# The NSA values and 48 narrow columns of a layer as one product of 304 moving columns

**Trace summary.** How to read it: one execution, slowest core, us unless ns; L and a number is a source line. 1 busy time by engine, 2 the same in 40 slices (tenths; PEclk the granted TensorE clock), 3 DMA queues, 4 the chain that set the end, 5 groups by cost and what they waited for, 6 DMA issues and landing times.

```text
span 1695.1 us, 23436 instructions
## 1 busy us (share of the span) xinstructions
PE 1649.9 (97%) x9552; PEld 1235.8 (73%) x9552; DVE 929.3 (55%) x1574; ACT 712.3 (42%) x1065; POOL 155.4 (9%) x140
## 2 busy tenths in 40 slices
PE   8999999988998999999999999999999999999998
PEld 7986434443444389888788888889979878888886
DVE  6684111211111177756579787436756567978744
ACT  4563111111111146645546465323654464555532
POOL 0011000000000012323200000000223310000000
PEclk9999999999999999999999999999999999999999
DMA  8358999999999975444454544546543455445552
GB/s 332 138 223 350 417 414 410 429 428 430 428 429 424 417 278 195 171 162 154 155 201 149 196 169 185 205 149 249 210 163 113 162 174 186 187 155 193 199 208 87
DMA packets 45056, 420.50 MB, mean 248 GB/s; under 512 B 4128, under 2 KB 11936, under 8 KB 18592
## 3 DMA queue, kind: packets, MB, share of 16 engines
q1 hardware_dynamic: 44960, 419.14, 63.1%
HBM read 417.26 MB, written 1.87 MB: 247 GB/s over the span
## 4 chain that ended last, share of the span: by engine, by line
PE 88%; DMA 8%; DVE 1%; issue 1%; ACT 0%; SPq 0%; POOL 0%; POOLq 0%; DVEq 0%; ACTq 0%
PE bank L1387 9%; PE bank L2110 7%; PE bank L1661 6%; DMA work_mem<-in_w 6%; PE bank L1659 5%; PE bank L1660 5%; PE bank L1685 5%; PE bank L1686 5%; PE bank L1691 5%; PE bank L1413 4%; PE bank L2119 4%; PE bank L1588 3%; PE bank L1595 3%; PE bank L1589 3%; DMA wring<-in_w 3%; PE bank L1068 1%
## 5 line engine op out<-in xcount | busy, mean ns | idle before, releaser
L3279 DVE TENSOR_TENSOR w_lo<-wring,w_hi 128x2048 fp32r<-128x2048 f32 x84 | 192.0, 2290 | 110.0 <-ACT w_hi L2442 110.0
L2442 ACT ACTIVATE w_hi_early<-wring 128x2048 fp32r<-128x2048 f32 x82 | 157.0, 1916 | 208.3 <-PE bank L1691 122.0
L2442 ACT ACTIVATE w_hi<-wring 128x2048 fp32r<-128x2048 f32 x84 | 161.0, 1917 | 191.8 <-PE bank L1660 91.8
L3279 DVE TENSOR_TENSOR w_lo<-wring,w_hi_early 128x2048 fp32r<-128x2048 f32 x82 | 197.9, 2416 | 43.8 <-ACT w_hi_early L2442 43.6
L1387 PE MATMUL bank<-wring,gates_mem 128*64 128x512 f32 x720 | 163.2, 595 | 6.3 <-DMA wring<-in_w 6.2
L3193 DVE TENSOR_TENSOR gates_mem<-bank,gates_mem 128x512 f32<-128x512 f32 x32 | 22.1, 691 | 240.8 <-ACT gates_mem L2388 127.2
L1685 PE MATMUL bank<-w_hi_early,mixed 128*128 128x512 f32 x384 | 151.7, 395 | 0.0
L1686 PE MATMUL bank<-w_hi_early,mixed 128*128 128x512 f32 x384 | 149.7, 390 | 0.0
L2110 PE MATMUL bank<-mixed,w_hi 128*128 128x512 f32 x512 | 123.0, 391 | 0.0
L1387 PEld LDWEIGHTS bank<-wring,gates_mem 128*64 128x64 f32 x720 | 52.8, 137 | 94.9 <-issue 93.9
L2110 PEld LDWEIGHTS bank<-mixed,w_hi 128*128 128x128 f32 x512 | 94.0, 188 | 18.1
(11 more groups left out here) (566 smaller groups left out, 3118.2 us busy)
## 6 DMA issues: line engine op xcount, KB each, us to landing
wring<-in_w SPq DMA_DIRECT2D x154, 2048.0 KB, 8.7
work_mem<-in_w SPq DMA_DIRECT2D x32, 2048.0 KB, 17.0
gates_mem<-rel_skew SPq DMA_DIRECT2D x16, 512.0 KB, 8.9
wring<-in_w SPq DMA_DIRECT2D x5, 1024.0 KB, 10.0
work_mem<-in_w SPq DMA_DIRECT2D x2, 1024.0 KB, 15.6
work_mem<-in_w SPq DMA_DIRECT2D x4, 512.0 KB, 18.7
cst<-in_const SPq DMA_DIRECT2D x1, 1224.0 KB, 13.0
prm<-in_prm SPq DMA_DIRECT2D x3, 381.0 KB, 9.3
```

The source lines that it names most:

```text
L2442: act.activation(hi, w, ACT.Copy).then_inc(hi_ready, 2 if h == 1 else 1)
L3279: dve.tensor_tensor(lo, w, hi, ALU.subtract).then_inc(lo_ready, 2 if h == 1 else 1)
```

**Timings so far.**

| what | before |
|---|---|
| median of 3 runs | 1697.82 us |
| profiled execution: its own time, its span | 1696.86 us, 1695.1 us |
| PE (TensorE) busy | 1649.9 us, 97% |
| DVE, ACT busy | 929.3 us (55%), 712.3 us (42%) |
| granted clock, mean | 0.994 |
| one 256-column matmul, split weights (L1595) | 283 ns |
| one 512-column matmul, split weights (L1661) | 389 ns |
| idle of PE that the view of waits lists, 645 to 1165 us | 0.3 us |
| the same, 1188 us to the end | none |
| one split half, 2048 values a row: ACT L2442, DVE L3279 | 1.9 us, 2.3 us |
| copies of the gates, 128x32, a pair (L2525) | 0.43 us |

**Reference program.**

```python
def hybrid_layer(x, positions, norm_mix, w_in, ...):
    h = rms_norm(x, norm_mix)            # 256 x 1024
    proj = h @ w_in
    (nsa_q, nsa_kc, nsa_vc, nsa_ks, nsa_vs, nsa_kw, nsa_vw, nsa_g,   # vs, vw: 128 columns each; g: 24
     sb_q, sb_k, sb_v,
     gla_q, gla_k, gla_v, gla_a, gla_g,                              # gla_a: 16 (low rank)
     fox_q, fox_k, fox_v, fox_f,                                     # fox_f: 8
     gate_logits) = jnp.split(proj, offsets, axis=-1)
    y_nsa = nsa_mixer(...)               # uses sigmoid(nsa_g) per token and head
    y_sb, y_gla, y_fox = ...             # gla: log_sigmoid(gla_a @ w_alpha + b_alpha); fox: log_sigmoid(fox_f + b_f)
    ...
    x = x + mixed @ w_out
    return x + square(relu(rms_norm(x, norm_ff) @ w_ff1)) @ w_ff2
```

**Change tried.** The 304 used columns become one product with the tokens as output rows. Each half of the chunk is now half of k (4 of 8 pieces) with all 304 columns, so a half to be split has 1216 values in each row. `wide_tokens`, which already serves the wide fills, is called for both halves one behind the other, with a bank for each 128 tokens; the queries' rope products come behind both. The gates arrive with tokens on the partitions, and only the 16 low-rank columns have to be turned, by two transposes instead of the gates' two; these read what ScalarE copied from the banks. In ScalarE's list the split of the next chunk (`next_hi(4)`) stood behind the copies of the values and now stands ahead of the six copies (low rank, gates, values for each bank). TensorE waits for both banks to be read before the transposes.

```diff
@@ plan_layer
-                        ("nsa_v", 1), ("rope_q", 2), ("narrow", 1), ("hid", 1), ("nsa_f", 1)):
+                        ("nsa_v", TT), ("rope_q", 2), ("hid", 1), ("nsa_f", 1)):
@@ weight_half
-        if c in WIDE_CHUNKS or 26 <= c < 28:
+        if c == 3:
+            k, n, kts, cols = 8, 512, slice(4 * second, 4 * second + 4), slice(0, NSA_V_COLS)
+        elif c in WIDE_CHUNKS or 26 <= c < 28:
             k, n, kts, cols = 8, 512, slice(4 * second, 4 * second + 4), slice(0, 512)
@@ when the DMA of chunk 6 may overwrite the slot of chunk 3
-        uses = {0: ("nsa_k", 2), 1: ("nsa_q", 1), 2: ("hid", 0), 3: ("narrow", 0), 4: ("hid", 1), ...
+        uses = {0: ("nsa_k", 2), 1: ("nsa_q", 1), 2: ("hid", 0), 3: ("nsa_v", 1), 4: ("hid", 1), ...
@@ TensorE, wide_tokens (twice)
-                    out, rows = psum[j.bank][:, :], slice(i * P, (i + 1) * P)
+                    out, rows = psum[j.bank][:, 0:w[0].shape[2]], slice(i * P, (i + 1) * P)
@@ TensorE, the layer's list
-            split_tokens(layer["nsa_v"][0], half_ready(4), 0, S)
+            wide_tokens(layer["nsa_v"], high_half(4), 0, 4)
+            wide_tokens(layer["nsa_v"], high_half(5), 1, 5)
             for n in range(2):
                 rope_of("rope_q", n, [q_n[:, 2 * n + t, :] for t in range(2)])
-            w = half_ready(5)
-            j = layer["narrow"][0]
-            free(j, l)
-            for part, x_part in ((w[0], h_hi), (w[0], h_lo), (w[1], h_hi)):
-                for k in range(KT):
-                    mm = pe.matmul(psum[j.bank][:, 0:S], part[:, k, 0:P], x_part[:, k, :], ...)
-                if x_part is h_lo:
-                    mm.then_inc(half_used, 1)
-            mm.then_inc(bank_full[j.bank], 1)
             hid_cmp(1)
-            in_sbuf(layer["narrow"], l)
+            in_sbuf(layer["nsa_v"], l)
             j = layer["nsa_f"][0]
             free(j, l)
             for i in range(TT):
-                pe.transpose(psum[j.bank][:, 32 * i:32 * i + 32], narrow[:, i * P:(i + 1) * P], ident[0:32, 0:32])
-            pe.transpose(psum[j.bank][0:4 * KT, P:2 * P], at2["b_gate"], ident).then_inc(bank_full[j.bank], 1)
+                pe.transpose(psum[j.bank][0:GLA_RANK, i * P:(i + 1) * P], low_rank[:, i, :], ident)
+            pe.transpose(psum[j.bank][0:4 * KT, S:S + P], at2["b_gate"], ident).then_inc(bank_full[j.bank], 1)
@@ ScalarE
             hid_copy(0)
-            j = layer["nsa_v"][0]
-            full(j, l)
-            for i in range(TT):
-                ins = act.activation(v_n[:, i, :], psum[j.bank][:, i * S:(i + 1) * S], ACT.Copy, scale=in_rstd[:, i:i + 1])
-            ins.then_inc(bank_read[j.bank], 1)
             next_hi(4)
-            j = layer["narrow"][0]
-            full(j, l)
-            act.activation(narrow, psum[j.bank][0:32, 0:S], ACT.Copy)
-            act.activation(a_low, psum[j.bank][32:32 + GLA_RANK, 0:S], ACT.Copy).then_inc(bank_read[j.bank], 1)
+            for i, j in enumerate(layer["nsa_v"]):
+                full(j, l)
+                out, scale = psum[j.bank], in_rstd[:, i:i + 1]
+                act.activation(low_rank[:, i, :], out[:, S + 32:NSA_V_COLS], ACT.Copy, scale=scale)
+                act.activation(fg[:, i, :], out[:, S:S + 32], ACT.Copy, scale=scale)
+                act.activation(v_n[:, i, :], out[:, 0:S], ACT.Copy, scale=scale).then_inc(bank_read[j.bank], 1)
             next_hi(5)
             hid_copy(1)
-            full(layer["nsa_f"][0], l)
-            act.activation(bias_rows[0:4 * KT, :], psum[layer["nsa_f"][0].bank][0:4 * KT, P:2 * P], ACT.Copy)
-            for i in range(TT):
-                ins = act.activation(fg[:, i, :], psum[layer["nsa_f"][0].bank][:, 32 * i:32 * i + 32], ACT.Copy,
-                                     scale=in_rstd[:, i:i + 1])
-            ins.then_inc(bank_read[layer["nsa_f"][0].bank], 1)
+            j = layer["nsa_f"][0]
+            full(j, l)
+            act.activation(a_low, psum[j.bank][0:GLA_RANK, 0:S], ACT.Copy).then_inc(low_rank_ready, 1)
+            act.activation(bias_rows[0:4 * KT, :], psum[j.bank][0:4 * KT, S:S + P], ACT.Copy).then_inc(bank_read[j.bank], 1)
@@ VectorE
-            j = layer["narrow"][0]
-            dve.wait_ge(bank_read[j.bank], j.count(l))
-            dve.tensor_tensor(a_low, a_low, token_factor[0:GLA_RANK, :], ALU.mult).then_inc(low_rank_ready, 1)
-            j = layer["nsa_f"][0]
-            dve.wait_ge(bank_read[j.bank], j.count(l))
+            for j in layer["nsa_v"]:
+                dve.wait_ge(bank_read[j.bank], j.count(l))
```

More of the change, by code:

```diff
@@ L267 @@
 GATE_CHUNKS = (8, 9, 13, 17, 18, 19, 20, 21)
+NSA_V_COLS = S + 32 + GLA_RANK
 WIDE_CHUNKS = (7, 12, 15, 16) + GATE_CHUNKS
@@ L527, in program @@
     lf_fox, lse_fox = stat(16), stat(16)
-    narrow = gates_mem[0:32, 5376:5376 + S]
+    low_rank = view(gates_mem, 5376, TT, GLA_RANK)
     lf_twice = view(gates_mem, 4104, TT, 72)
@@ L845, in _ @@
         sp.end_ifs()
-        uses = {0: ("nsa_k", 2), 1: ("nsa_q", 1), 2: ("hid", 0), 3: ("narrow", 0), 4: ("hid", 1), 8: ("gates", 1), 9: ("gates", 3),
+        uses = {0: ("nsa_k", 2), 1: ("nsa_q", 1), 2: ("hid", 0), 3: ("nsa_v", 1), 4: ("hid", 1), 8: ("gates", 1), 9: ("gates", 3),
                 13: ("gates", 5)}
@@ L1661, in split_b @@
                 return pe.matmul(out, x[0][:, kt, rows], w[1][:, k, :], start=False, stop=last)
-            def split_tokens(j, w, first, cols, used=True):
-                free(j, l)
-                for i in range(TT):
-                    out, rows = psum[j.bank][:, i * cols:(i + 1) * cols], slice(i * P, (i + 1) * P)
-                    for k in range(KT):
-                        pe.matmul(out, h_hi[:, k, rows], w[0][:, k, first:first + cols], start=(k == 0), stop=False)
-                        mm = pe.matmul(out, h_lo[:, k, rows], w[0][:, k, first:first + cols], start=False, stop=False)
-                    if used and i == TT - 1:
-                        mm.then_inc(half_used, 1)
-                    for k in range(KT):
-                        mm = pe.matmul(out, h_hi[:, k, rows], w[1][:, k, first:first + cols], start=False, stop=(k == KT - 1))
-                mm.then_inc(bank_full[j.bank], 1)
             def wide_tokens(jobs, w, second, low):
@@ L1753, in _ @@
             hid_cmp(0)
-            split_tokens(layer["nsa_v"][0], half_ready(4), 0, S)
+            wide_tokens(layer["nsa_v"], high_half(4), 0, 4)
+            wide_tokens(layer["nsa_v"], high_half(5), 1, 5)
             for n in range(2):
                 rope_of("rope_q", n, [q_n[:, 2 * n + t, :] for t in range(2)])
-            w = half_ready(5)
-            j = layer["narrow"][0]
-            free(j, l)
-            for part, x_part in ((w[0], h_hi), (w[0], h_lo), (w[1], h_hi)):
-                for k in range(KT):
-                    mm = pe.matmul(psum[j.bank][:, 0:S], part[:, k, 0:P], x_part[:, k, :],
-                                   start=(x_part is h_hi and part is w[0] and k == 0), stop=(part is w[1] and k == KT - 1))
-                if x_part is h_lo:
-                    mm.then_inc(half_used, 1)
-            mm.then_inc(bank_full[j.bank], 1)
             hid_cmp(1)
-            in_sbuf(layer["narrow"], l)
+            in_sbuf(layer["nsa_v"], l)
             j = layer["nsa_f"][0]
@@ L2509, in _ @@
             hid_copy(0)
-            j = layer["nsa_v"][0]
-            full(j, l)
-            for i in range(TT):
-                ins = act.activation(v_n[:, i, :], psum[j.bank][:, i * S:(i + 1) * S], ACT.Copy, scale=in_rstd[:, i:i + 1])
-            ins.then_inc(bank_read[j.bank], 1)
-            next_hi(4)
-            j = layer["narrow"][0]
-            full(j, l)
-            act.activation(narrow, psum[j.bank][0:32, 0:S], ACT.Copy)
-            act.activation(a_low, psum[j.bank][32:32 + GLA_RANK, 0:S], ACT.Copy).then_inc(bank_read[j.bank], 1)
+            next_hi(4)
+            for i, j in enumerate(layer["nsa_v"]):
[4 more added lines that the diff above has]
+                act.activation(v_n[:, i, :], out[:, 0:S], ACT.Copy, scale=scale).then_inc(bank_read[j.bank], 1)
             next_hi(5)
             hid_copy(1)
-            full(layer["nsa_f"][0], l)
-            act.activation(bias_rows[0:4 * KT, :], psum[layer["nsa_f"][0].bank][0:4 * KT, P:2 * P], ACT.Copy)
-            for i in range(TT):
-                ins = act.activation(fg[:, i, :], psum[layer["nsa_f"][0].bank][:, 32 * i:32 * i + 32], ACT.Copy,
-                                     scale=in_rstd[:, i:i + 1])
-            ins.then_inc(bank_read[layer["nsa_f"][0].bank], 1)
+            j = layer["nsa_f"][0]
+            full(j, l)
+            act.activation(a_low, psum[j.bank][0:GLA_RANK, 0:S], ACT.Copy).then_inc(low_rank_ready, 1)
+            act.activation(bias_rows[0:4 * KT, :], psum[j.bank][0:4 * KT, S:S + P], ACT.Copy).then_inc(bank_read[j.bank], 1)
             def compress(kind, n):
@@ L2536, in compress @@
```

(4 more changed lines are left out.)

**Effect.** The kernel needs nearly the same time, 0.27% more.

The changed kernel takes 1702.58 us, the median of 8 runs (1700.71 to 1704.95), against 1697.95 us for the kernel before (8 runs): a ratio of 1.0027, 95% interval 1.0018 to 1.0037. It is slower by 4.6 us where about 1.4 us were forecast, and above the stated range.

A forecast was written before the change was run, and what follows sets the result against it. The prediction took TensorE to bound both layers; 0.9 + 0.5 us for later transposes, 0.2 for wider ones, less 0.2 for shorter splits, made 1.4 us slower: 1699.2 us, range 1696.0 to 1701.2.

The forecast's parts named there:

- TensorE bounds the stage and nothing behind takes a delay up: Both layers: TensorE is busy 97% of the span and waits almost nowhere behind this stage, so gains or losses reach the end.
- 304 columns cost 0.14 us each, so 1.9 us a layer are saved: Value and gate products, per layer: 72 x 0.12 = 8.6 us become 48 x 0.14 = 6.7 us, if TensorE could run on.
- the 3.8: Microseconds saved on TensorE's products over both layers, if TensorE could run on; the forecast expected that it can't.
- The copies behind the split hold the transposes back, 0.7 us a layer net: Transposes wait for ScalarE's copies behind the next chunk's split: 0.9 us later in the first layer, 0.5 in the second.
- the sum: Both layers: 0.9 + 0.5 for later transposes, 0.2 for their wider columns, less 0.2 for shorter splits: 1.4 us slower.
- the 1.7 reckoned: ScalarE's six copies behind the split, in us: 0.84 for values, 0.43 for gates, some 0.4 for the low rank.
- the 0.1 us a layer set down for wider transposes: Low-rank transposes on TensorE: 128 moving columns instead of 32 add some 0.1 us a layer.
- a wait was priced at its length: Transposes in both layers: the later starts, 0.9 and 0.5 us, entered the forecast as just that much lost time.
- The strongest way to the other side: Next chunk lands earlier or copies overlap TensorE's work: full 3.8 us kept, 1694.0 us; faster by over 0.2% had chance 0.12.

**Why the prediction missed.**

The main cause of the slowdown is one wait in each layer: TensorE stands still for 2.5 to 3.4 us ahead of the low-rank transposes, because ScalarE copies the products only after it has split the next weight chunk, whose DMA lands late. With the copies moved ahead of that split, and nothing else, the kernel took 1696.8 us for 1702.0 to 1702.8 us of the unaltered change and 1697.9 us of the kernel before. The loss of 4.4 us (ratio 1.0026) has two parts. With TensorE given useless products in the wait, so that its clock held, the kernel took 1699.1 us, a ratio of 1.0012: about 2.0 us are the wait itself, net of the saved products. The other 2.4 us are the clock. Each ratio is good to about 1.5 us, but the profiles give the same split: with the useless products the stretch of TensorE's work that the change touches (the touched stretch below) grew by 2.2 us over both layers, without them by 4.4 us on average of three profiles.

- **TensorE bounds the stage and nothing behind takes a delay up: right.** The kernel before with a wait of 1.7 and 1.0 us put ahead of its own transposes took 1700.5 us instead of 1697.9. From the end of the touched stretch in the second layer to the end of the program, the kernel before and the changed one alike took 500.3 to 500.4 us.
- **304 columns cost 0.14 us each, so 1.9 us a layer are saved: right.** The 48 products took 6.78 us in the profile, and TensorE, counted from the first of them, reached the second hidden product 1.93 us sooner than before. That this gave nothing is the order of work behind them; with the copies ahead of the split 1.1 us by the medians and 0.7 us in the profile were left of the 3.8, with an interval of the ratio (0.9984 to 1.0002) that just includes no change. Each layer then waits 1.0 us for the next half's split, which starts when its DMA lands.
- **The copies behind the split hold the transposes back, 0.7 us a layer net: the right mechanism, a little short.** In three profiles of the changed kernel the touched stretch grew by 0.70 and 2.11, 2.39 and 2.65, 2.43 and 2.97 us. Five of the six hold a clock fall of 1.5 us. Without it they grew by 0.6 to 1.5 us, 1.0 us on average, or 1.9 us over both layers where the sum had 1.4. The six copies took 1.5 us, not more than the 1.7 reckoned, and the 0.1 us a layer set down for wider transposes did not show (0.22 us for the two, against 0.24 before); but the chunk they stand behind landed up to 1 us later after the first hidden product than in the kernel before (9.5 to 10.4 us against 9.0 and 9.5). Why it did was not isolated.
- **The step that failed: a wait was priced at its length.** The sum had no term for the clock. In five of six such waits the granted clock fell behind them: the mean over the next 4 us was 0.58 to 0.65, products of 256 columns started 0.21 us apart for 0.12, and the same work took 7.35 instead of 5.87 us. At 1.5 us a fall, five falls in six layers make 2.5 us a run, and keeping TensorE busy gave back 2.4 us by the ratios. The one wait that had no fall behind it was 2.76 us long, while one of 1.72 us, put into the kernel before, had one: at this place a fall followed six of the seven waits of 1.7 to 3.4 us and none of the six of 0.9 to 1.1 us. In the first block, whose code no run changed, a fall followed 23 of the 32 waits of 2.6 to 3.4 us for weights. So such a wait makes a fall likely and not certain, and that none came in the two layers with TensorE kept busy could be chance in the profile alone; the times of that kernel's 11 runs speak against it.
- **The strongest way to the other side**, in which the next chunk lands earlier or the copies overlap and 3.8 us are kept, did not come. The range ended 1.4 us short of the measured time, on the side of the missing term.

The Trainium skill, page "TensorE: Matmul & The Clock Gate", section "What's actually happening", says that "the default state is throttled, and activity releases the throttle". The traces of this stage agree: the products behind a wait began or soon went on at half the rate and came back by themselves while TensorE worked on, and with the engine kept busy no fall was seen in either layer. Idle time is not the only thing that goes ahead of a fall, though, as the first block shows (last section). The same page's section "HAM oscillation — how this bites in real kernels" prices the penalty at half of the throttled time. By that, an estimate from the window of 0.58 is 3.4 us throttled (4 us x 0.42 x 2) and 1.7 us lost; the rows measured 1.5 us.

**What to carry to other kernels.**

When work is reordered on an engine that bounds the kernel, look at the list of the engine that empties its banks: a copy that the bottleneck waits for belongs ahead of anything that itself waits for a DMA, and here one line moved was worth 5 us. Price a new wait of the matmul engine at its length plus the clock that may fall behind it, and look for that fall in the distance between matmuls or in windows of a few us, since busy time and 40-us slices hide it. A saving on the bottleneck ends at the next arrival: of 3.8 us of products about 1 us (0.7 in the profile, 1.1 by the medians) was left even with the order mended, as the next chunk's split set the start.

**What the runs showed that was not expected.**

Adding work made the kernel faster: twenty useless products in each layer, 2.4 us each time, took it from 1702.8 to 1699.1 us. A clock fall is not certain either, as the first layer of the first profile shows (a wait of 2.76 us, then 1.00). Twelve runs of the changed kernel on one chip spread over 5.7 us (1699.9 to 1705.6); but 31 runs of the kernel before, which has no such wait in its layers, spread over 5.5 us as well (1695.6 to 1701.1), so these falls are not needed for the spread.

The stretch ahead of the layers varies too. The first product of the layers started at 603.7, 603.1, 603.8 and 603.3 us in four profiles and at 605.6, 605.9, 606.3 and 607.0 us in the four others, with the same code ahead; three of these four late ones are the changed kernel unaltered, but the kernels with its code ahead of the layers are found on both sides. A clock fall goes with part of it. Between 36 and 45 us the clock fell in all four late profiles and in none of the four others; the windows of 20 us, first of the kernel before and then of the changed kernel's first profile:

```profile
40.00:60.00 20.00, 20.00 (x168) 18.55 (x167) 15.23 (x27) 13.17 (x20) 0.00 (x0) 1.00 0.56 195
```

```profile
40.00:60.00 20.00, 20.00 (x156) 18.55 (x155) 15.27 (x27) 13.34 (x20) 0.00 (x0) 0.92 0.49 168
```

At about 102 us, by the start of one and the same product, the late four were behind the others by 1.2 us on average, at the start of the layers by 2.7 us. No wait of TensorE stands ahead of this fall: the engine was busy all the time, the last 2.8 us with eight products of only 32 contraction rows, which the early profiles have too. Why the clock fell there in some executions only, and where the other 1.5 us come from, stayed open. That the late start is chance and no part of the slowdown is borne out by the sums: over the kernel before, the touched stretch of the changed kernel grew by 4.4 us on average of three profiles, and its median by 4.1 to 4.9 us.
